# The bias of the spatial gate, moved from a TensorE product to a VectorE addition

## What was changed

The row of ones times the bias row leaves the gate's accumulation in PSUM, and with it ScalarE's copy that makes the bias row in bfloat16. VectorE gets one more pass per gate. It adds the broadcast float32 bias to the products while it reads them from PSUM and writes float32 to `vF`; a second pass multiplies that with `uT`. TensorE's next gate now waits for the first of the two passes, its output product for the second.

```diff
--- before.py
+++ after.py
@@ -163,7 +163,7 @@
                 yield 1.0, ("u", g, l, c)
                 if c % 2:
                     yield 0.0, ("lnid", g, l, c // 2)
-            yield 0.0, ("bsrow", g, l)
+            yield 0.0, ("wsconv", g, l)
             for t in range(4):
                 yield 0.5, ("lnadd", g, l, t)
             yield from join_steps(g, l, 0, alone)
@@ -344,7 +344,6 @@
 
     lnt = [L[:, 0:1024], L[:, 1024:2048]]
     bstage = L[:, 2048:3072]
-    bsrow = L[:, 3072:3584].bitcast(BF16)
     sbias = [L[:, i * 640:(i + 1) * 640] for i in range(2)]
     bias = [L[:, 1280 + i * 640:1280 + (i + 1) * 640] for i in range(2)]
     P = [L[:, 2560 + i * 320:2560 + (i + 1) * 320].bitcast(BF16) for i in range(3)]
@@ -495,13 +494,13 @@
         a_set = mark("act_set")
         a_relu, a_fsq = mark("act_relu"), mark("act_fsq")
         a_psq, a_hs, a_msq = mark("act_psq"), mark("act_hs"), mark("act_msq")
-        a_v, a_u, a_ln, a_bs = mark("act_v"), mark("act_u"), mark("act_ln"), mark("act_bs")
+        a_v, a_u, a_ln = mark("act_v"), mark("act_u"), mark("act_ln")
         a_k, a_vv, a_q = mark("act_k"), mark("act_vv"), mark("act_q")
         a_exp, a_oT = mark("act_exp"), mark("act_oT")
 
         d_set, d_self = mark("dve_set"), mark("dve_self")
         d_sqr, d_raw, d_rs, d_fadd, d_hn = mark("dve_sqr"), mark("dve_raw"), mark("dve_rs"), mark("dve_fadd"), mark("dve_hn")
-        d_hq = mark("dve_hq")
+        d_hq, d_biased = mark("dve_hq"), mark("dve_biased")
         d_vn, d_gate, d_mul, d_madd = mark("dve_vn"), mark("dve_gate"), mark("dve_mul"), mark("dve_madd")
         d_sb, d_PT, d_on = mark("dve_sb"), mark("dve_PT"), mark("dve_on")
         block = es.enter_context(nc.Block())
@@ -750,15 +749,11 @@
                     if t == 0:
                         pe.wait_ge(*a_u.at(g, l, 7))
                         pe.wait_ge(*a_set.at("ws", l))
-                        pe.wait_ge(*a_bs.at(g, l))
                     else:
-                        pe.wait_ge(*d_gate.at(g, l, t - 1))
+                        pe.wait_ge(*d_biased.at(g, l, t - 1))
                     pe.wait_ge(*d_vn.at(g, l, t))
-                    for half in range(2):
-                        pe.matmul(bank(4 + half), lhsT=ones_row[:, :], rhs=bsrow[:, half * 512:(half + 1) * 512], start=True, stop=False)
-                        for g4 in range(4):
-                            gi = 4 * half + g4
-                            i = pe.matmul(bank(4 + half)[:, tcol(g4)], lhsT=vn(g % 2, t)[:, tcol(gi)], rhs=wsT[:, l, gi, :], start=False, stop=(g4 == 3))
+                    for gi in range(8):
+                        i = pe.matmul(pair45[:, tcol(gi)], lhsT=vn(g % 2, t)[:, tcol(gi)], rhs=wsT[:, l, gi, :], start=True, stop=True)
                     i.then_inc(*p_gate.tick(*at))
                 if name == "out":
                     g, l, p, t = at
@@ -904,7 +899,7 @@
                     c, i, n, first = pre_cols(norm, t)
                     act.wait_ge(*d_rs.at(norm, first))
                     act.activation(out=hs[t][:, :], in_=hcur[norm[1] % 2][:, t, :], func=AF.Copy, scale=c[:, n + i:n + i + 1]).then_inc(*a_hs.tick(*at))
-                if name == "bsrow":
+                if name == "wsconv":
                     g, l = at
                     if (g, l) == gmlps[0]:
                         for i in range(2):
@@ -913,8 +908,6 @@
                                            func=AF.Copy).then_inc(*a_set.tick("ws", i))
                         act.wait_ge(m_hm, 16)
                         act.activation(out=hmrow[0:1, :], in_=stage[0:1, 2176:2688], func=AF.Copy).then_inc(*a_set.tick("hm"))
-                    act.wait_ge(m_bs, 16 * (gmlps.index((g, l)) + 1))
-                    act.activation(out=bsrow, in_=bstage, func=AF.Copy).then_inc(*a_bs.tick(*at))
                 if name == "v":
                     g, l, half, t = at
                     act.wait_ge(*p_v.at(*at))
@@ -1074,7 +1067,14 @@
                     dve.wait_ge(*p_gate.at(*at))
                     if t == 0:
                         dve.wait_ge(*a_u.at(g, l, 7))
-                    dve.tensor_tensor(out=uT[:, :, tcol(t)], in0=pair45.rearrange("p (g i) -> p g i", g=8),
+
+                    if t == 0:
+                        dve.wait_ge(m_bs, 16 * (gmlps.index((g, l)) + 1))
+                    if t - 2 in TILES[p]:
+                        dve.wait_ge(*d_madd.at(g, l, p, t - 2))
+                    dve.tensor_tensor(out=vF[:, t, :], in0=pair45, in1=bstage, op=ALU.add).then_inc(*d_biased.tick(g, l, t))
+                    dve.wait_ge(*d_biased.at(g, l, t))
+                    dve.tensor_tensor(out=uT[:, :, tcol(t)], in0=vF[:, t, :].rearrange("p (g i) -> p g i", g=8),
                                       in1=uT[:, :, tcol(t)], op=ALU.mult).then_inc(*d_gate.tick(g, l, t))
                 if name == "mmul":
                     g, l, p, t = at
```

## What the kernel has to compute

```python
def gmlp_spatial_gating(h, w_in, ln_g, ln_b, w_s, b_s, w_out):
    """u * (W_s v + b) per 128-frame block and per channel group.
    w_s: (G,128,128); b_s: (G,128); w_out: (W,D)."""
    uv = jax.nn.gelu(h @ w_in)
    u, v = jnp.split(uv, 2, axis=-1)
    v = layer_norm(v, ln_g, ln_b)
    ...
    sv = jnp.einsum('gij,bnjgd->bnigd', w_masked, v)
    sv = sv + jnp.transpose(b_s)[None, None, :, :, None]
    gate = sv.reshape(bsz, seq, GMLP_WIDTH)
    return (u * gate) @ w_out

# in reference(), per layer
m = gmlp_spatial_gating(rms_norm(h, g[0]), ...)      # or attention
h = h + rms_norm(m, g[1])
f = sq_relu_mlp(rms_norm(h, g[2]), w_up[layer], w_down[layer])
h = h + rms_norm(f, g[3])
```

## Where the time went without the edit

| | before |
|---|---|
| time, median of 3 | 3792.16 us (3791.3 to 3803.85) |
| the profiled execution: its time | 3786.28 us |
| the profiled execution: span of its slowest core (core 2) | 3784.8 us |
| spans of the eight cores | 3754.0 to 3784.8 us |
| TensorE busy | 3398.3 us, 90% |
| VectorE busy | 1899.5 us, 50% |
| ScalarE busy | 1596.8 us, 42% |
| product of the row of ones (L758) | 80, busy 31.2 us with the overlapped ends |
| products with the spatial weights (L761) | 320, busy 31.9 us with the overlapped ends |
| gate on VectorE (L1077) | 40, 48.8 us, 1220 ns each |
| post-norm's gain on VectorE (L1086) | 72, 88.1 us, 1224 ns each |

### Profiler output for the unedited kernel

How to read it: one execution, slowest core, us unless ns; L and a number is a source line. 1 busy time by engine, 2 the same in 40 slices (tenths; PEclk the granted TensorE clock), 3 DMA queues, 4 the chain that set the end, 5 groups by cost and what they waited for, 6 DMA issues and landing times.

```text
span 3784.8 us, 65810 instructions; the slowest of 8 cores (3754.0 to 3784.8 us)
## 1 busy us (share of the span) xinstructions
PE 3398.3 (90%) x21936; PEld 1796.9 (47%) x21936; DVE 1899.5 (50%) x4442; ACT 1596.8 (42%) x3036; POOL 46.8 (1%) x92
## 2 busy tenths in 40 slices
PE   3789899999898999979999999999999998888887
PEld 1344444444553455445445544445544554465564
DVE  2434344333663556456456645355645663545653
ACT  2323233424543264444436442335443644444452
POOL 0000000000000000000000000000000000000000
PEclk8899999999999999999999999999999999999999
DMA  9997798635449963866643345544345334466565
GB/s 188 207 235 236 176 214 234 207 139 152 147 126 224 219 179 120 197 161 157 238 163 118 122 165 175 184 141 151 112 165 170 121 119 159 137 237 232 196 216 211
DMA packets 115240, 667.10 MB, mean 176 GB/s; under 512 B 12769, under 2 KB 13025, under 8 KB 47330
## 3 DMA queue, kind: packets, MB, share of 16 engines
q1 hardware_dynamic: 102242, 570.61, 44.0%
q0 software_dynamic: 12672, 92.28, 14.9%
HBM read 654.45 MB, written 100.66 MB: 200 GB/s over the span
## 4 chain that ended last, share of the span: by engine, by line
PE 62%; DMA 16%; DVE 10%; issue 8%; ACT 4%; DVEq 1%; SPq 1%; ACTq 0%; POOLq 0%
PE PS L674 17%; PE PS L695 17%; PE PS L710 16%; DMA L<-rb 4%; DMA mslot<-m_keep 3%; PE PS L838 3%; DMA m_keep<-mslot 2%; PE PS L828 2%; DMA hcur<-x 2%; DMA f_keep<-fslot 2%; PE PS L848 1%; PE PS L728 1%; DVE vF L1086 1%; DVE L L1105 1%; ACT hs L901 1%
## 5 line engine op out<-in xcount | busy, mean ns | idle before, releaser
L695 PE MATMUL PS<-hnT,fslot 128*128 128x512 bf16 (+1 forms) x4704 | 1014.4, 360 | 32.1 <-DMA fslot<-w_up 16.1
L710 PE MATMUL PS<-fslot,hidT 128*128 128x512 bf16 x4160 | 989.0, 383 | 1.0 <-DVE hnT L1008 0.9
L695 PEld LDWEIGHTS PS<-hnT,fslot 128*128 128x128 bf16 x4704 | 449.7, 99 | 439.8 <-issue 54.7
L957 ACT ACTIVATE L<-L,stat 128x640 bf16<-128x640 f32 x512 | 424.2, 828 | 412.9 <-DVE stat L1105 210.3
L710 PEld LDWEIGHTS PS<-fslot,hidT 128*128 128x128 bf16 x4160 | 392.9, 99 | 425.3 <-issue 20.4
L1001 DVE TENSOR_TENSOR hidT<-rtmp 128x512 bf16<-128x512 bf16 (+1 forms) x640 | 251.3, 397 | 645.6 <-ACT rtmp L876 628.1
L1105 DVE CUSTOM_DVE_ANT_0 L<-PS,L 128x640 f32<-128x640 f32 x512 | 421.5, 823 | 163.0 <-PE PS L831 91.6
L876 ACT ACTIVATE rtmp<-PS 128x512 bf16<-128x512 f32 (+1 forms) x640 | 347.4, 546 | 184.6 <-PE PS L695 150.9
L674 PE MATMUL PS<-hnT,mslot 128*128 128x512 bf16 (+1 forms) x1216 | 275.6, 374 | 43.3 <-DMA mslot<-m_keep 19.8
L1112 DVE COPY L<-PS 128x640 bf16<-128x640 bf16 x512 | 250.3, 489 | 87.7 <-PE PS L848 75.7
L934 ACT ACTIVATE hs<-PS 128x1024 bf16<-128x1024 f32 x72 | 73.7, 1023 | 507.8 <-PE PS L674 507.8
(11 more groups left out here) (121 smaller groups left out, 3068.2 us busy)
## 6 DMA issues: line engine op xcount, KB each, us to landing
fslot<-f_keep SPq DMA_DIRECT2D x247, 1024.0 KB, 6.0
mslot<-m_keep SPq DMA_DIRECT2D x96, 1024.0 KB, 6.7
L<-rb SPq DMA_DIRECT2D x160, 320.0 KB, 4.0
f_keep<-fslot SPq DMA_DIRECT2D x46, 1024.0 KB, 14.1
fslot<-w_up POOLq DMA_DIRECT2D x23, 1024.0 KB, 12.5
fslot<-w_down POOLq DMA_DIRECT2D x23, 1024.0 KB, 13.0
gb<-norm_g SPq DMA_DIRECT2D x40, 512.0 KB, 8.1
m_keep<-mslot SPq DMA_DIRECT2D x20, 1024.0 KB, 11.1
```

Source lines behind the costliest of these rows:

```text
L695: i = pe.matmul(bank(j % 4)[:, cols], lhsT=wf[:, kc, tcol(j % 4)], rhs=hnT[g % 2][:, kc, cols], start=(kc == 0), stop=(kc == 7))
L710: i = pe.matmul(bank(t), lhsT=hidT[:, 8 * s + kk, tcol(t)], rhs=wf[:, kk, :], start=(s == 0 and kk == 0), stop=(s == 3 and kk == 7))
L957: act.activation(out=P[n % 3], in_=sbias[n % 2], func=AF.Exp, scale=-1.0, bias=c_max[:, n % 4:n % 4 + 1], accum_out=c_sum[:, n % 16:n % 16 ...
```

## Timing with the edit

Slower: a run takes 0.91% more time than it did.

| | before | after |
|---|---|---|
| time, median | 3791.8 us | 3830.59 us |
| ratio after to before | | 1.0091, 95% interval [1.0066, 1.0117] |
| the same on another chip | | 1.0100, 95% interval [1.0080, 1.0121] |
| profiled execution: its time | 3786.28 us | 3830.13 us |
| profiled execution: span of its slowest core | 3784.8 us (core 2) | 3828.6 us (core 4) |

A forecast was written before the change was run, and what follows sets the result against it. The prediction took TensorE, busy 90% of the span, as the bound. Nine joins add 24 us, the lone mixer gives back perhaps 1 and shorter weight waits a few: about +20 us, 3811 us, range 3792 to 3826.

The forecast's parts named there:

- The products with the row of ones give 17 us where TensorE is never kept waiting.: In the joins of the ten gMLP mixers: two products removed per gate save 0.43 us each gate, 17 us in all.
- 1.4 us are added at a gate; the first tile gains 0.43, the second and third lose 0.85 each, the last 1.4: 2.7 us per join.: In an interleaved join's four gates: the added VectorE pass with its handover costs 1.4 us each, netting +2.7 us per join.
- a slack of 0.64: In the steady join before the change: 0.64 us between the gate's end on VectorE and the output product's start.
- Over nine joins +24 us.: Nine joins interleaved with products of another group's MLP: each grows by 2.7 us, together +24 us.
- The mixer that runs alone gives 1 us back, shorter waits for weights a few more.: The gMLP mixer not interleaved saves perhaps 1 us; shorter later waits for weights save a few more.

## Review

### Why the direction was forecast and the size was not

The kernel became slower, as forecast, by 0.9%: 3830.6 us where 3811 us, 3792 to 3826, had been forecast. The increase was 38.8 us in the medians where 19 had been forecast.

**The main cause.** The change puts a second VectorE pass between the gate's products and the output product, in the joins of the gMLP mixers, where VectorE's queue had almost no slack. TensorE takes its work in order and stands still: its waits for the gate rose from 13.9 us in 12 waits to 53.6 us in 30 on the slowest core, and within 0.4 us of that on every other. Adding the pass alone, with the products with the row of ones kept, made the kernel 0.71% slower [0.44%, 0.99%], 29 us on its chip. A pass of the same length behind the gate, where no product waits for it, left the kernel (without any bias) at 3789.7 us, a median of two, against 3792.7 us without any pass and 3797.2 us for the kernel before on that chip. So it is the place of the pass and not its 49 us of VectorE's time.

**"The products with the row of ones give 17 us where TensorE is never kept waiting."** Right as a condition, and it hardly held. Their price, 0.43 us per gate, was right. Removed alone, with no pass in their place, they gave 4.5 us (ratio 0.9982, an interval that includes no change at all), as TensorE then waited about 15 us more, for VectorE and for transfers. Once the pass was there they gave nothing: the ten joins sum to 433.9 us without these products and to 433.2 us with them.

**"1.4 us are added at a gate; the first tile gains 0.43, the second and third lose 0.85 each, the last 1.4: 2.7 us per join."** For the join that it was read from the sum held. The two passes take 2.55 us in place of 1.22 us, 1.33 more; the second and third output products start 0.83 us later than before, counted from the start of their gate's products (by the forecast's own figures 1.4 less a slack of 0.64 is 0.76 and not 0.85); the join grew by 2.6 us, a mean over the cores. At the last tile there was luck: the wait for the gate grew by the forecast 1.4 us (1.46 to 2.85), but the shorter gate saves its 0.43 us there too, which the forecast did not take off, and TensorE lost just these in a wait of 0.42 us for VectorE that the forecast did not have.

**"Over nine joins +24 us."** This step failed. It multiplied the slack of one join by nine. The nine grew by 30.6 us: five by 2.6 to 3.2 us and one by 1.8, but two by 3.6 and 3.8 us and one by 7.2 us. In those three TensorE already had gaps ahead of the second and third outputs in the kernel before, 2.4 and 0.6 us in the first of them and 0.3 to 0.5 us in the other two, where an unhindered product follows after 0.22 us. There was no slack to absorb anything, and the products removed had been hidden in waits. All three share their MLP with steps of other groups besides the gMLP mixer, the fifth join with the keys and values of one group and the first norm of another. This could have been read before, though not as a rule: the second join had 0.6 us ahead of its second output too and grew by 2.7 us. Of the fifth join's 7.2 us nearly 3 are the clock's (5.7 us more at the lower level); on a core that kept the full clock it grew by 4.7 us.

**"The mixer that runs alone gives 1 us back, shorter waits for weights a few more."** Neither came. The lone join grew by 2.7 us, with 2 us more of gaps ahead of its output products and 4 us more at the lower clock. TensorE's waits for transfers were 67 us after and 62 us before, a mean over the cores of single executions, and not shorter. By the forecast's own figures this is about 7 us of the miss.

**The term that was missing is TensorE's clock.** The forecast charged a wait with its own length. Behind the longer waits the granted clock was often at 0.50 in place of 1.00, 1.2 in place of 2.4 GHz, and the products there take up to twice as long: in one join a wait of 3.73 us was followed by 16 products in 6.37 us in place of 3.61. The profiled execution shows 228 us at the lower level, a mean over the eight cores, against 189 us before. With idle products put into TensorE's waits, and VectorE's chain left as it was, the kernel was 8.7 us faster on the same chip (3817.8 against 3826.5 us) and its mean granted clock rose from 0.9710 to 0.9728; on another chip it also ended nearer to the kernel before (1.0071 times, where the kernel after has 1.0091 and 1.0100). The Trainium skill, TensorE: Matmul & The Clock Gate, section "What's actually happening", describes the lower clock as the state of rest that activity releases; the filled waits agree with it. The intervals overlap, so the size of these 8.7 us is not settled, and they need not be the whole share of the clock. An estimate from the mean granted clocks on that chip, 0.9742 before and 0.9710 after, is 0.0032 of 3810 us, 12 us of a loss of 34; the waits are the greater part.

Outside the joins no separate cost of the pass is seen. In the profiled executions the stretches between the joins are 15 us longer than in the kernel before (3381.6 us in place of 3366.5, means over the cores). But the kernel with the pass behind the gate has 3381.3 us there, with the same 17 us of products removed, and the profiled execution of the kernel before was itself a quick one: its cores have a mean span of 3767.0 us, where later executions of it had medians of 3778.6 and 3776.3 us on two chips. So the joins hold most of the loss, and what remains between them is not resolved beyond their share of the clock.

### What to carry to other kernels

Before work is moved from a busy engine to an idle one, find out who waits last at that place: TensorE was busy 90% of the span and VectorE 50%, and yet in this stretch VectorE set the pace, so that relief for TensorE was worth nothing once the pass was there, and most of the added 1.3 us per gate came through as waits, 40 us for 40 gates. Read the slack at each repetition and not at one: three crowded joins of nine held 14.6 of their 30.6 us. Add the price of the clock to long waits of TensorE, and if a pass must be added, put it behind the result that TensorE waits for. The Trainium skill, Perfetto Trace Analysis, section "Optimization Strategies", gives the same order: where the matmul engine idles, optimize the engine that it waits for; the trace agrees, with 53.6 us of such waits.

### What the hardware showed beyond that

- A dependent pair of VectorE passes over 128x1024 took 2.55 us from start to end, and 0.10 us of that was the handover through the semaphore (2898.41 + 1.22 to 2899.73). Both passes took 1.22 to 1.23 us, the one that reads float32 from PSUM and SBUF and writes float32 as well as the one that reads SBUF alone and writes bfloat16. By the Trainium skill, VectorE: DVE Perf Modes, section "The TRN2 errata — SBUF-src ops pay a fixed extra latency per instruction", a float32 addition takes (N+151)/0.96 ns, an estimate of 1224 ns for 1024 elements; the trace agrees, with 1215 to 1226 ns for the 40 added passes, one of whose operands is in PSUM.
- TensorE's granted clock reacts to waits of this size in some executions and not in others: the fifth join on core 4 kept 1.00 throughout in one execution of the kernel after (44.7 us) and had a mean of 0.90 in another (49.1 us), with the same instructions and the same gaps ahead of its output products to 0.02 us.
- Idle products can raise the speed of a kernel: with 24 of them in each of nine joins, 47 us of TensorE's time by their cadence of 0.216 us, placed where TensorE would have waited, it was 8.7 us faster, with overlapping intervals.
